# Feed-forward gate and up projections: the first token sums made at the seam, ahead of the norm's root

## The diff under test

The two gain copies (ACT) and four differences (DVE) of the first group, k = 0, are moved from the feed-forward block into the seam in front of it, after the last residual columns and ahead of `row_root` and `row_rstd`, for the two seams that lead into a feed-forward block. Inside the block, the high and low part of group 0 come at the start, around the first Silu and the first product, and every later step of the groups comes earlier against the splits and pairs. The tile `tokens_gained` moves to another place in SBUF; its old one overlaps the squares of the residual, which are in use at the seam. No arithmetic is added or removed.

```diff
+BEFORE_FFN = {0: 1, 3: 2}
...
-        XG = place("tokens_gained", [P, 2, S], 120)
+        XG = place("tokens_gained", [P, 2, S], 70)
...
+            def tokens_gained(n, k):
+                for e in range(2):
+                    ins = A(XG[:, e, :], X[:, 2 * k + e, :], ACT.Copy, scale=par(f"g_ffn{n}_pre", 2 * k + e))
+                ins.then_inc(sem("ffn_copied"), 1)
...
             def boundary(b, name, gain, next_gain, following):
...
+                if b in BEFORE_FFN:
+                    tokens_gained(BEFORE_FFN[b], 0)
                 row_root(f"pre{b}")
                 split_hi(SLOT0[following] + AHEAD + 1)
...
@@ ACT, inside ffn(n) @@
+                token_sums_hi(0)
                 silu(0)
-                gained_tokens(0)
+                gained_tokens(1)
                 split_hi(base + 5)
                 silu(1)
-                token_sums_hi(0)
-                gained_tokens(1)
                 split_hi(base + 6)
+                token_sums_hi(1)
+                gained_tokens(2)
                 split_hi(base + 7)
                 silu(2)
-                token_sums_hi(1)
-                gained_tokens(2)
-                split_hi(base + 8)
                 token_sums_hi(2)
                 gained_tokens(3)
+                split_hi(base + 8)
+                token_sums_hi(3)
                 split_hi(base + 9)
                 silu(3)
-                token_sums_hi(3)
                 split_hi(base + 10)
                 weight_sums_hi(5)
...
+            def tokens_summed(n, k):
+                dve.wait_ge(sem("ffn_copied"), ffn_copy(n, f"scale{k}"))
+                b11, b12, b21, b22 = [XG[:, e, tokens(h)] for e in range(2) for h in range(2)]
+                chain.link(TT(TR[:, k, 0], b12, b11, ALU.subtract))
+                chain.link(TT(TR[:, k, 1], b22, TR[:, k, 0], ALU.subtract))
+                TT(TR[:, k, 2], b22, b12, ALU.subtract)
+                TT(TR[:, k, 3], b21, TR[:, k, 1], ALU.subtract).then_inc(sem("ffn_summed"), 1)
...
             def boundary(b, name, factor, gain=None, following=None):
...
                     lo(1, DK - 1)
+                    if b in BEFORE_FFN:
+                        tokens_summed(BEFORE_FFN[b], 0)
                     row_rstd(f"pre{b}")
...
@@ DVE, inside ffn(n) @@
                 gate(0)
+                token_sums_lo(0)
                 product(0)
                 split_lo(base + 5)
                 gate(1)
-                token_sums(0)
+                token_sums(1)
                 split_lo(base + 6)
                 product(1)
-                token_sums_lo(0)
-                token_sums(1)
+                token_sums_lo(1)
+                token_sums(2)
                 split_lo(base + 7)
                 gate(2)
-                token_sums_lo(1)
-                token_sums(2)
+                token_sums_lo(2)
+                token_sums(3)
                 split_lo(base + 8)
                 product(2)
-                token_sums_lo(2)
-                token_sums(3)
+                token_sums_lo(3)
                 split_lo(base + 9)
                 gate(3)
-                token_sums_lo(3)
                 weight_sums(5)
                 product(3)
                 first_slot_lo(5)
```

More of the change, by code:

```diff
@@ L939, in gained_tokens @@
                 def gained_tokens(k):
-                    for e in range(2):
-                        ins = A(XG[:, e, :], X[:, 2 * k + e, :], ACT.Copy, scale=par(f"g_ffn{n}_pre", 2 * k + e))
-                    ins.then_inc(scaled, 1)
+                    tokens_gained(n, k)
                 def token_sums_hi(k):
@@ L1659, in token_sums @@
                 def token_sums(k):
[L1660 to L1665, removed]
+                    tokens_summed(n, k)
                 def token_sums_lo(k):
```

## What the kernel has to compute

```python
def rmsnorm(x, g):
    x32 = x.astype(jnp.float32)
    y = x32 * lax.rsqrt(jnp.mean(x32 * x32, axis=-1, keepdims=True) + EPS)
    return (y * g.astype(jnp.float32)).astype(x.dtype)

def swiglu(h, w_gu, w_down):
    gu = h @ w_gu                        # 1024 -> 2 * 2816
    g, u = jnp.split(gu, 2, axis=-1)
    return (jax.nn.silu(g) * u) @ w_down

f = swiglu(rmsnorm(h, ffn1_pre_g[l]), ffn1_w_gu[l], ffn1_w_down[l])
h = h + 0.5 * rmsnorm(f, ffn1_post_g[l])
```

## Baseline

| what | value |
|---|---|
| time, median of 3 | 1951.35 us (1951.14 to 1951.55) |
| profiled execution: its time, its span | 1950.59 us, 1948.9 us |
| TensorE busy (PE) | 1898.9 us, 97% of the span |
| VectorE (DVE), ScalarE (ACT) busy | 1204.7 us (62%), 904.4 us (46%) |
| granted TensorE clock, mean | 0.995 of full speed |
| tokens_gained copy (ACT, L941), median | 708 ns, x16 |
| token_sums difference (DVE, L1662 to L1665), median | 418 to 426 ns, x32 |
| token_sums_hi (ACT, L946), token_sums_lo (DVE, L1669) | 1053 ns, 1226 ns, x8 each |

### Its profile

How to read it: one execution, slowest core, us unless ns; L and a number is a source line. 1 busy time by engine, 2 the same in 40 slices (tenths; PEclk the granted TensorE clock), 3 DMA queues, 4 the chain that set the end, 5 groups by cost and what they waited for, 6 DMA issues and landing times.

```text
span 1948.9 us, 27025 instructions
## 1 busy us (share of the span) xinstructions
PE 1898.9 (97%) x10832; PEld 1585.7 (81%) x10832; DVE 1204.7 (62%) x2015; ACT 904.4 (46%) x1592; POOL 91.4 (5%) x109
## 2 busy tenths in 40 slices
PE   7999999999999999999999999999999999999997
PEld 6688877888887988888878887878898787988886
DVE  5678845644467666622728989894745477666523
ACT  4355642533345233522527777974535454233421
POOL 0100000000020000000200000111200020000000
PEclk9999999999999999999999999999999999999999
DMA  7211122232313233333222221123152222233332
GB/s 279 67 55 44 55 71 60 83 104 84 108 54 109 87 109 98 95 95 92 89 76 76 66 66 55 55 82 92 55 152 87 87 87 86 87 109 96 94 95 63
DMA packets 49438, 170.63 MB, mean 88 GB/s; under 512 B 5520, under 2 KB 8080, under 8 KB 48928
## 3 DMA queue, kind: packets, MB, share of 16 engines
q1 hardware_dynamic: 48816, 166.73, 28.0%
q0 software_dynamic: 496, 2.16, 0.3%
HBM read 166.77 MB, written 2.10 MB: 87 GB/s over the span
## 4 chain that ended last, share of the span: by engine, by line
PE 83%; DVE 11%; ACT 3%; issue 2%; DMA 0%; SPq 0%; DVEq 0%; ACTq 0%
PE acc L2085 52%; PE bank L2085 8%; PE bank L2417 3%; PE bank L2418 3%; PE bank L2419 3%; DVE w_lo L1248 2%; PE acc L2241 2%; PE bank L2177 2%; PE acc L2653 1%; PE bank L2361 1%; ACT w_hi L635 1%; PE bank L2495 1%; PE bank L2466 1%; DVE bank L1328 1%; PE bank L2640 1%
## 5 line engine op out<-in xcount | busy, mean ns | idle before, releaser
L1248 DVE TENSOR_TENSOR w_lo<-w_raw,w_hi 128x1024 fp32r<-128x1024 f32 (+2 forms) x306 | 364.6, 1198 | 253.0 <-ACT w_hi L635 248.8
L2085 PE MATMUL acc<-act_hi,w_hi 128*128 128x512 f32 (+1 forms) x1096 | 430.0, 392 | 17.8 <-DVE w_lo L1248 9.8
L2085 PE MATMUL acc<-act_lo,w_hi 128*128 128x512 f32 (+1 forms) x1096 | 419.2, 383 | 0.0
L2085 PE MATMUL acc<-act_hi,w_lo 128*128 128x512 f32 (+1 forms) x1096 | 416.5, 383 | 0.0
L635 ACT ACTIVATE w_hi<-w_raw 128x1024 fp32r<-128x1024 f32 (+2 forms) x306 | 314.6, 1031 | 218.9 <-PE acc L2085 188.4
L2085 PEld LDWEIGHTS acc<-act_hi,w_hi 128*128 128x128 f32 x1096 | 206.5, 188 | 63.4 <-issue 13.5
L2085 PEld LDWEIGHTS acc<-act_hi,w_lo 128*128 128x128 f32 x1096 | 205.8, 188 | 44.5 <-issue 1.2
L2085 PEld LDWEIGHTS acc<-act_lo,w_hi 128*128 128x128 f32 x1096 | 206.6, 189 | 42.4 <-issue 2.2
L2085 PE MATMUL acc<-ffn_lo,w_hi 128*128 128x512 f32 (+1 forms) x352 | 134.2, 381 | 0.0
L2085 PE MATMUL acc<-ffn_hi,w_lo 128*128 128x512 f32 (+1 forms) x352 | 134.2, 381 | 0.0
L2085 PE MATMUL acc<-ffn_hi,w_hi 128*128 128x512 f32 (+1 forms) x352 | 134.2, 381 | 0.0
(11 more groups left out here) (529 smaller groups left out, 3958.1 us busy)
## 6 DMA issues: line engine op xcount, KB each, us to landing
w_raw<-w_all SPq DMA_DIRECT2D x282, 512.0 KB, 3.5
w_raw<-w_all SPq DMA_DIRECT2D x16, 384.0 KB, 3.2
residual<-xT SPq DMA_DIRECT2D x8, 256.0 KB, 7.9
cmp_w_k<-w1k SPq DMA_DIRECT2D x1, 2048.0 KB, 8.5
cmp_w_v<-w1v SPq DMA_DIRECT2D x1, 2048.0 KB, 12.6
w_raw<-w_all SPq DMA_DIRECT2D x8, 256.0 KB, 2.6
out_t<-residual SPq DMA_DIRECT2D x16, 128.0 KB, 1.8
ret_decay<-decay POOLq DMA_DIRECT2D x4, 256.0 KB, 3.4
```

Of the source, the lines that this page charges most:

```text
L1248: TT(WL[:, c % RAW_RING, 0:nb * P], WR[:, c % RAW_RING, 0:nb * P], WH[:, c % HI_RING, 0:nb * P].bitcast(F32), ALU.subtract).then_inc(s_lo, 1)
L2085: ins = MM(bank[:, cols], w[:, at, k * P:(k + 1) * P], x, start=first and r == 0 and k == 0, stop=last and r == 2 and k == nb - 1)
```

## Forecast, written ahead of the run

TensorE was taken to bound the kernel, waiting for operand splits before the first seven-product pair. Removing both waits, 2 x 4.5 = 9.1 us, less 0 to 0.3 us per block, gave 1942.4 us, range 1940.8 to 1945.5.

## Measured

Change in run time: -0.71%.

The changed kernel took 1937.62 us (median of four, 1937.12 to 1938.38) against 1951.45 us beside it: ratio 0.9929, 95% interval 0.9912 to 0.9947. The profiled execution took 1937.12 us with a span of 1935.4 us, 13.5 us shorter than before.

What follows compares the result with a forecast made beforehand.

Steps and rivals of the forecast that it cites:

- the last operand split: Before the first seven-product pair: TensorE waits 4.5 us per block for slot base+11's split; the whole wait goes.
- the two idle times of DVE that were to close mostly: Inside the block: 3.3 us (split waiting for its high part) and 3.3 us (low parts waiting for theirs) mostly close.
- the work moved to the seam: Two gain copies and four sums need about 3 us where ACT and DVE idle over 4 us, so cost nothing.
- the 1.0 us by which the split of the sixth slot is delayed: Slot base+5's split, behind the first high part, ends at 594.7 instead of 593.7 us; TensorE wants it at 594.9.
- The 0 to 0.3 us that were taken off for it: Loss allowed per block at slot base+5, subtracted from the 9.1 us gain.
- the way to no gain at all: Slot base+5's delay grows through the ring, early slots and first pair wait: 1952 us; chance within 0.2% 0.05, slower 0.02.
- The sum: Both feed-forward blocks: 2 x 4.5 = 9.1 us gained, less 0 to 0.3 us per block, giving 1942.4 us.

## Review

### Why the prediction was right in its direction and too small in its gain

**The main cause of the measured gain** of 13.8 us (1951.45 to 1937.62 us) is that TensorE no longer waits in front of the first seven-product pair (two slots of weights multiplied by seven products of half size in place of eight) of each feed-forward block. In the profiles the two waits were worth 9.1 us by themselves, and the pairs behind them took 4.3 us more at TensorE's lower clock; together that is 13.4 of the 13.5 us by which the span fell. With the changed kernel's order kept and waits of 5.2 us put back by idle work on DVE, the kernel took 1952.3 us against 1951.4 us before: the whole gain was gone.

**That TensorE was bound there by the last operand split (the low part of a weight slot, made by DVE), and that the change would take the wait whole, was right.** The forecast had the list of DVE end about 7 us earlier, near 620.6 us, with over 2 us to spare. The trace after has it end at 621.3 us on a time axis that runs 0.4 us later, and the pair start at 623.4 us without a wait: 2.1 us to spare. Of the two idle times of DVE that were to close mostly, the split's wait of 3.3 us for its high part closed whole, and the low parts' waits, 3.3 us together, fell to 1.8 us only.

**That the work moved to the seam, where one branch ends and the next begins, would cost nothing there was right.** With the two gain copies in front of its root, ACT still waited 3.2 us for the row sums, where it had waited 4.5 us, and DVE, with four more differences, 1.7 us in place of 4.3 us (first block).

**That the 1.0 us by which the split of the sixth slot is delayed would stay within its margin was right.** The high part of the first token sums runs ahead of the Silu's table load (588.7 and 589.8 us in the trace), and so that split ended at 595.1 us, against 593.7 us before; 0.4 us of that is the shift of the whole trace, 1.0 us the delay that was forecast. TensorE wanted it near 589.73 + 24 x 0.232 = 595.3 us, the starts there follow each other at 0.23 us (595.17, 595.40, 595.63), and no wait stands among them. The 0 to 0.3 us that were taken off for it were 0, and the delay did not grow from slot to slot, as the way to no gain at all had it.

**The sum failed because it lacked a term: what TensorE's clock does behind the wait.** It priced a wait of 4.5 us at 4.5 us, and put what the wait does to the pair behind it at nothing, without a reason. The lower end of the range, 1940.8 us, left 1.6 us for anything more, and the two pairs gave back 4.3 us. In the kernel before, the granted clock was 1.00 of 2.4 GHz up to the wait, and 0.50, that is 1.2 GHz, for the first 5.9 us of the pair in the first block and 3.0 us in the second. Matmuls of 256 columns followed each other at 0.213 us there and at 0.118 us once it had risen, and the pairs took 14.5 and 13.2 us in place of 11.7 us: 2.8 + 1.5 = 4.3 us. The trace held these rows before the prediction; the row of the pair's first matmul, 0.58 us long where the same shape takes 0.28 us after the change, was among those it rested on. With the term, 9.1 + 4.3 = 13.4 us gives 1938.0 us.

**That the clock follows the wait, and not the old order of the work beside it, was tested from both sides.** With the old order kept and the wait filled by 19 matmuls whose result nobody reads, the clock stayed at 1.00 and the first pair took 11.8 us. With the new order and the wait put back, the clock was low again behind both waits and the pairs took 13.3 and 13.2 us. The Trainium skill says in "TensorE: Matmul & The Clock Gate", section "HAM oscillation — how this bites in real kernels", that gaps in which TensorE idles put it back to the lower clock; the rows of this kernel agree for waits of 4.5 and 5.2 us.

**What the clock costs is not fixed.** Filling the wait saved 2.3 us of the 4.3 us at the median (1949.1 against 1951.4 us, ratio 0.9987, interval 0.9978 to 0.9996), and in the profiled execution 3.4 us were lost to low stretches at 1210 to 1220 us and 1305 to 1310 us, where the kernel before had shown full clock. One of these two places was low, too, in the profile with only the first sums moved to the seam (the first, 1.7 us) and in that with the waits put back (the second, 1.7 us). What decides whether the clock falls there is not settled, and so the runs show what the low clock costs the pair, but not that a kernel's whole time follows the pair alone. The changed kernel, timed again, had one such stretch, near 1300 us, and took 1.3 us longer between its pairs than in the first profile; its five times still lay between 1937.0 and 1938.1 us, so the gain of the change does not rest on a lucky execution.

**Neither part of the change does it alone.** With only the copies and differences of the first group at the seam and the old order in the block, the wait was 2.3 us in each block and the kernel took 1944.7 us. With only the high part of the seventh slot sent ahead of the token sums in ACT's list, it was 1.3 us and 1942.4 us. The second is one line, and takes the larger part of the wait; only the whole change leaves slack.

### What to carry to other kernels

A wait of TensorE costs more than its own length when the matmuls behind it start at the lower clock: compare the length of the first matmuls behind each wait with the same shape elsewhere, and read the granted clock of that stretch, before the gain of removing it is summed. When one engine makes the high part that another needs, what stands ahead of that step in the first engine's list is as good a lever as the length of the second engine's list: here one step moved took 3.2 of 4.5 us off the wait. Follow both in-order lists item by item; done by hand from the rows, that placed the end of the list within a microsecond. And time an experiment on the clock several times: one profile can hold a low stretch in a place that the change does not touch.

### What the runs showed of the hardware that was not expected

The lower clock stood behind the wait more than in it: over the 4.5 us of the first wait the mean was 0.94, over the 6 us behind it 0.50. Two waits of the same length did not cost the same: 5.9 and 3.0 us at 1.2 GHz behind two waits of 4.5 us, and with two waits of 2.3 us in one execution the clock fell behind one and not behind the other. The Trainium skill says in "TensorE: Matmul & The Clock Gate", section "What's actually happening", that the number of matmuls at the lower clock at the start of a kernel varies from run to run of the same kernel; here it varied from one wait to the next within one execution, 27 and about 13 matmuls. Behind the two waits of 1.3 us in front of the pairs no such stretch was seen in the one profile that has them; but around a gap of 1.8 us that TensorE has near 1213 us, the kernel with the wait filled showed a low stretch (the 40 matmuls behind it took 4.07 us) and the kernel before did not (2.40 us). In both kernels the clock falls to 0.50 at the very end, about 8 us before the end of the span (from about 1941 us before and 1927 us after the change), where TensorE has nothing left to do and nothing is lost by it.

The column of the granted clock does not show every slow stretch. At the start of the kernel before, from 9.2 to 12.5 us, it reads 1.00, yet the matmuls of 512 columns there, behind a first wait of 9.25 us, start every 0.43 us (11.09, 11.52, 11.95 us) and from 14 us on every 0.23 us. The 0.43 us are twice the 0.213 us of 256 columns at 1.2 GHz, so the spacing of equal matmuls has to be read beside the column.
